# mLSTM rows turned by VectorE in 32x32 squares, with the value group ahead of the query-key group

## The edit

The 18 transpositions per head go from TensorE, with their banks. VectorE turns the rows instead, in 32x32 squares. A square of partitions 32i to 32i+31 (features) becomes one on partitions 32q to 32q+31 (tokens), so each instruction reads one quadrant of partitions and writes one, and treats all tiles of it together. Values: 32 turns per head, two behind each of units 8 to 23 of the group after the value group. Keys: 32 turns per head, four behind each of units 10 to 17.

So that values stand when the recurrence begins, the value group now comes first and the query-key group second. The recurrence's hooks then lie in the next head's value group. Values are split in units 25 (ScalarE) and 26 (VectorE) of the query-key group, decayed keys in units 21 and 22 of the recurrence. The doubling of the values by GpSimd goes; that of the keys stays for the scores. The turned rows take the memory of the low parts (`vraw` is `vtl`, `kraw` is `kwl`, `vdup` is `vth`), and `klast` gets room that the doubled values had.

```diff
+V_TURNS, V_FIRST, V_SPLIT = 32, 8, 25
+K_TURNS, K_FIRST, K_SPLIT = 32, 10, 21
...
+        pv = ExitStack()
+        keep(pv)("kwh_", [P, 4, DQK])
+        kraw = keep(pv)("kraw", [P, 2, DQK])
+        vdup = keep(pv)("vdup", [P, 3, DV])
+        vraw = keep(pv)("vraw", [P, 3, DV])
+        pv.close()
...
# ScalarE
+            def v_hi(h):
+                act.wait_ge(v_turned, V_TURNS * (h + 1))
+                for t, a, z in ((0, 0, P), (1, 0, P), (2, 0, 64)):
+                    nc.scalar.copy(vth[a:z, t, :], vraw[a:z, t, :]).then_inc(vth_d, 1)
+                nc.scalar.copy(vth[64:P, 2, :], vdup[64:P, 2, :]).then_inc(vth_d, 1)
...
+                    if k == K_SPLIT:
+                        act.wait_ge(wt_m, h + 1)
+                        act.wait_ge(k_turned, K_TURNS * (h + 1))
+                        for t in range(4):
+                            src = kraw[:, t, :] if t < 2 else klast[:, :]
+                            nc.scalar.activation(kwh[:, t, :], src, ACT.Copy, scale=wtmp[:, t:t + 1]).then_inc(kwh_d, 1)
...
# VectorE
+            def turn_v(h, n):
+
+                if n == 0:
+                    dve.wait_ge(ml_r, 4 * h + 2)
+                    for b in (1, 3):
+                        dve.wait_ge(free[b], use("ml", b, 0, h - 1) + 1 if h else use("ml0v", b) + 1)
+                i, q = n % 4, (n // 4) % 4
+                rs, fs = squares(q, i)
+                if n < 16:
+                    src = mvT[fs, :, 0:2 * P].rearrange("p e (t n) -> p t e n", t=2)[:, :, :, rs]
+                    dst = vraw[rs, 0:2, :].rearrange("p t (e n) -> p t e n", e=4)[:, :, :, fs]
+                else:
+                    at = LAST + SQUARE * (q % 2)
+                    src = mvT[fs, :, at:at + SQUARE]
+                    dst = (vraw if q < 2 else vdup)[rs, 2, :].rearrange("p (e n) -> p e n", e=4)[:, :, fs]
+                nc.vector.transpose(dst, src).then_inc(v_turned, 1)
...
+            def v_hooks(h):
+                def hooks(k):
+                    if V_FIRST <= k < V_FIRST + V_TURNS // 2:
+                        for n in range(2):
+                            turn_v(h, 2 * (k - V_FIRST) + n)
+                    if k == V_SPLIT + 1:
+                        for t, n in enumerate((P, P, 64)):
+                            dve.wait_ge(vth_d, 4 * h + t + 1)
+                            tt(vtl[0:n, t, :], vraw[0:n, t, :], vth[0:n, t, :].bitcast(f32), ALU.subtract)\
+                                .then_inc(vtl_d, 1)
+                return hooks
...
+                    if K_FIRST <= k < K_FIRST + K_TURNS // 4:
+                        if k == K_FIRST:
+                            dve.wait_ge(ml_r, 4 * h + 4)
+                        for n in range(4):
+                            turn_k(h, 4 * (k - K_FIRST) + n)
...
# TensorE
-                        qk_ready(h)
-                        pe.wait_ge(dup_d, 2 * h + 2)
-                        fill(phase, 6, 0, i)
-                        for t in range(2):
-                            for d in range(2):
-                                ins = tr(bank[6][:, 256 * t + P * d:256 * t + P * d + P],
-                                         mkT[:, d, TOK[t][0]:TOK[t][0] + P], ident)
-                        ins.then_inc(full[6], 1)
...
                     if k == 3:
+                        qk_ready(h)
+                        pe.wait_ge(dup_d, h + 2)
                         fill(phase, 5, 0, i)
...
-                    if k == 8:
-
-                        pe.wait_ge(dup_d, 2 * h + 3)
-                        for t, b, nth in ((0, 6, 1), (1, 7, 1), (2, 4, 1)):
-                            fill(phase, b, nth, i)
-                            apart()
-                            for e in range(4):
-                                ins = tr(bank[b][:, P * e:P * e + P], ml_keys(mvD[:, e, :], t), ident)
-                            ins.then_inc(full[b], 1)
...
             for h in range(0, 3):
-                group(U_ML + 2 * KT + h * (2 * KT), "ml", 0, h, 0, mlstm("ml", h, h), queries=2)
-                group(U_ML + 3 * KT + h * (2 * KT), "ml", 1, h, 0)
+                group(U_ML + 2 * KT + h * (2 * KT), "ml", 0, h, 0, mlstm("ml", h, h))
+                group(U_ML + 3 * KT + h * (2 * KT), "ml", 1, h, 0, queries=2)
```

More of the change, by code:

```diff
@@ L586, in get_state, with between @@
                 if h:
-                    sp.wait_ge(free[7], use("ml", 7, 4, h - 1) + 1)
+                    sp.wait_ge(free[7], use("ml", 7, 2, h - 1) + 1)
                 sp.dma_start(n0row[:, :], state_n[0, ds(h, 1), :]).then_inc(n0_in, 16)
             def ml(b0, h):
[L591 to L599, removed]
+                group(b0, OFF_MV + h * DV, between=lambda n: turn_rows("step", 6, 7) if n == 3 and h == 0 else None)
+                def between(n):
                     if n == 2 and h == 0:
                         for e in range(2):
-                            sp.wait_ge(free[5], use("ml0qk", 5, 2 + e) + 1)
+                            sp.wait_ge(free[5], use("ml0v", 5, 2 + e) + 1)
                         sp.dma_start(mask[:, :], mlmask).then_inc(mask_in, 16)
@@ L611, in values @@
                         sp.dma_start(m_s.rearrange("a h -> h a"), rows["mrow"][:, NT - 1:NT]).then_inc(m_out, 16)
-                group(b0 + KT // 2, OFF_MV + h * DV, between=values)
+                for n in range(KT // 2):
+                    s = n % RAW_SLOTS
+                    for q in range(2):
+                        dst = raw[:, s, 512 * q:512 * q + 512].rearrange("p (s c) -> p s c", s=2)
+                        load(b0 + KT // 2 + n, s, dst, w_qk_t[:, 2 * n + q, :, ds(h * DQK, DQK)])
+                    between(n)
             for h in range(0, ML_HEADS):
@@ L1428, in mv_scale, with squares, turn_k @@
                     tt(mvT[:, ct, :], mvT[:, ct, :], rB[:, :], ALU.mult).then_inc(ml_r, 1)
-            qk_evict("ml0qk", 0, 0)
+            def squares(q, i):
+                return slice(SQUARE * q, SQUARE * q + SQUARE), slice(SQUARE * i, SQUARE * i + SQUARE)
+            def turn_v(h, n):
[13 more added lines that the diff above has]
+                nc.vector.transpose(dst, src).then_inc(v_turned, 1)
+            def turn_k(h, n):
+                i, q = n % 4, (n // 4) % 4
+                rs, fs = squares(q, i)
+                if n < 16:
+                    src = mkT[fs, :, 0:2 * P].rearrange("p d (t n) -> p t d n", t=2)[:, :, :, rs]
+                    dst = kraw[rs, :, :].rearrange("p t (d n) -> p t d n", d=2)[:, :, :, fs]
+                else:
+                    at = LAST + SQUARE * (q % 2)
+                    src = mkT[fs, :, at:at + SQUARE]
+                    dst = klast[rs, :].rearrange("p (d n) -> p d n", d=2)[:, :, fs]
+                nc.vector.transpose(dst, src).then_inc(k_turned, 1)
+            def v_hooks(h):
[9 more added lines that the diff above has]
+                return hooks
+            mv_evict("ml0v", 0, 0, 0)
             R = rows
@@ L1984, in _ @@
                 kv_units(j + 1, "step", j, attention("step", j, j))
[L1985 removed]
+            group(U_ML, "ml0v", 0, 0, 0, attention("ml0v", 0, 7), turn=(0, 1, 3, 2))
             def row_hooks(k):
```

187 lines of the change are left out of this document (83 added, 104 removed), and 6 rows, old and new, of the table PHASES.

## The computation

```python
q = heads(mq, ML_DQK)                       # ML_DQK = 256
k = heads(mk, ML_DQK) * (ML_DQK ** -0.5)
v = heads(mv, ML_DV)                        # ML_DV = 512
...
qk = einsum('bhtd,bhsd->bhts', q, k) * exp(D - m[..., None])
num = w_inter[..., None] * einsum('bhtd,bhde->bhte', q, C0) + einsum('bhts,bhse->bhte', qk, v)
den = w_inter * einsum('bhtd,bhd->bht', q, n0) + qk.sum(axis=-1)
h = num / maximum(abs(den), exp(-m))[..., None]
...
C1 = decay[..., None, None] * C0 + einsum('bhs,bhsd,bhse->bhde', ws, k, v)
n1 = decay[..., None] * n0 + einsum('bhs,bhsd->bhd', ws, k)
```

## Baseline

| | |
|---|---|
| median of 3 runs | 2028.53 us (2028.37 to 2028.76) |
| the profiled execution's own time | 2028.54 us |
| its span, first to last instruction | 2026.7 us |
| TensorE busy | 2014.1 us (99%) |
| VectorE busy | 1113.5 us (55%) |
| ScalarE busy | 905.0 us (45%) |
| GpSimd busy | 181.2 us (9%) |

### Its profile

How to read it: one execution, slowest core, us unless ns; L and a number is a source line. 1 busy time by engine, 2 the same in 40 slices (tenths; PEclk the granted TensorE clock), 3 DMA queues, 4 the chain that set the end, 5 groups by cost and what they waited for, 6 DMA issues and landing times.

```text
span 2026.7 us, 36097 instructions
## 1 busy us (share of the span) xinstructions
PE 2014.1 (99%) x14963; PEld 1983.9 (98%) x14963; DVE 1113.5 (55%) x2017; ACT 905.0 (45%) x1809; POOL 181.2 (9%) x206
## 2 busy tenths in 40 slices
PE   9999999999999999999999999999999999999998
PEld 9999999999999999999999999999999999999998
DVE  5545667777555445454455555444455665555454
ACT  5644455555444334343344444444444554343433
POOL 0001033333200000000000000000000000000000
PEclk9999999999999999999999999999999999999999
DMA  9665543333454454554545556555656566666665
GB/s 251 187 173 153 123 117 100 108 97 114 118 172 141 144 168 126 171 145 137 166 125 177 167 168 172 170 167 168 172 170 167 168 181 195 192 190 191 193 195 140
DMA packets 213819, 323.27 MB, mean 159 GB/s; under 512 B 25104, under 2 KB 89128, under 8 KB 213656
## 3 DMA queue, kind: packets, MB, share of 16 engines
q1 hardware_dynamic: 210408, 317.42, 54.4%
q10 hardware_dynamic: 3248, 3.54, 0.5%
HBM read 310.11 MB, written 9.62 MB: 158 GB/s over the span
## 4 chain that ended last, share of the span: by engine, by line
PE 96%; ACT 2%; DVE 1%; issue 1%; DMA 0%; SPq 0%; ACTq 0%; DVEq 0%
PE bank L1681 30%; PE bank L1685 29%; PE bank L1684 29%; PE bank L1952 1%; PE bank L1917 1%; PE bank L1854 1%; PE bank L1851 1%; PE bank L1853 1%; PE bank L1918 1%; ACT whi L739 1%; ACT rsb L831 0%; PE bank L1706 0%; PE bank L2037 0%; ACT rsb L829 0%; DVE wlo L1134 0%
## 5 line engine op out<-in xcount | busy, mean ns | idle before, releaser
L1134 DVE TENSOR_TENSOR wlo<-raw,whi 128x512 fp32r<-128x512 f32 (+1 forms) x1256 | 818.9, 662 | 855.2 <-ACT whi L739 852.5
L1681 PE MATMUL bank<-xsplit,whi 128*128 128x288 f32 (+2 forms) x4128 | 1219.7, 295 | 0.5 <-DVE wlo L1134 0.5
L1685 PE MATMUL bank<-xsplit,wlo 128*128 128x288 f32 (+2 forms) x4128 | 1211.9, 294 | 0.0
L1684 PE MATMUL bank<-xsplit,whi 128*128 128x288 f32 (+2 forms) x4128 | 1211.7, 294 | 0.0
L739 ACT CAST whi<-raw 128x512 fp32r<-128x512 f32 (+1 forms) x1256 | 706.7, 575 | 960.9 <-PE bank L1685 918.7
L1681 PEld LDWEIGHTS bank<-xsplit,whi 128*128 128x128 f32 (+1 forms) x4128 | 772.9, 187 | 3.4 <-DVE wlo L1134 1.3
L1684 PEld LDWEIGHTS bank<-xsplit,whi 128*128 128x128 f32 (+1 forms) x4128 | 773.1, 187 | 1.6 <-issue 1.0
L1685 PEld LDWEIGHTS bank<-xsplit,wlo 128*128 128x128 f32 (+1 forms) x4128 | 772.5, 187 | 0.0
L1681 PE MATMUL bank<-latents,whi 128*128 128x288 f32 (+1 forms) x352 | 113.4, 322 | 1.9 <-ACT vt L877 0.9
L1684 PE MATMUL bank<-latents,whi 128*128 128x288 f32 (+1 forms) x352 | 107.0, 304 | 0.0
L1685 PE MATMUL bank<-latents,wlo 128*128 128x288 f32 (+1 forms) x352 | 106.8, 303 | 0.0
(11 more groups left out here) (302 smaller groups left out, 1153.5 us busy)
## 6 DMA issues: line engine op xcount, KB each, us to landing
raw<-in_w_in_dram SPq DMA_DIRECT2D x313, 512.0 KB, 3.8
raw<-in_w_out_dram SPq DMA_DIRECT2D x128, 512.0 KB, 3.9
raw<-in_w_in_dram SPq DMA_DIRECT2D x146, 256.0 KB, 3.1
raw<-in_w_q_up_dram SPq DMA_DIRECT2D x48, 384.0 KB, 3.4
raw<-in_w_kv_up_dram SPq DMA_DIRECT2D x16, 512.0 KB, 3.6
xres<-in_x_prompt_dram SPq DMA_DIRECT2D x32, 128.0 KB, 3.8
out_dram<-ytok SPq DMA_DIRECT2D x28, 128.0 KB, 3.5
xt<-in_x_prompt_dram SPq DMA_DIRECT2D x7, 384.0 KB, 8.9
```

The source lines that it names most:

```text
L1134: ins = tt(lo, src, hi.bitcast(f32), ALU.subtract)
L1681: ins = mm(out, w_hi, m_hi, start=start, stop=False, **kw)
L1684: mm(out, w_hi, m_lo, start=False, stop=False, **kw)
L1685: return mm(out, w_lo, m_hi, start=False, stop=stop, **kw)
```

## Forecast, written ahead of the run

TensorE, busy 99% of the span, was taken as the bound. Keys 2.32, values 7.05 and the slow matmul behind them 0.32 us sum to 9.69: 2028.54 - 9.69 = 2018.8 us, range 2017.8 to 2022.0.

## On the chip

The kernel now needs 0.52% less time.

| | before | after |
|---|---|---|
| median of the runs | 2028.53 us | 2017.93 us (2017.52 to 2018.27, 4 runs) |
| ratio, 95% interval | | 0.9948, 0.9936 to 0.9959 |
| span of the profiled execution | 2026.7 us | 2015.9 us |

The account below looks back on a forecast made before the run.

Parts of the forecast that it names:

- What bounds the kernel: Whole kernel: TensorE is busy 99% of the span, VectorE 55%, so only what TensorE issues or waits for counts.
- What goes from TensorE: Heads: key transpositions 2.32 us, value transpositions with their wait 7.05, slow matmul behind the values 0.32; sum 9.69 us.
- the same loss behind unit 1 stays, since the Mh matmul stays: Behind the keys' block at unit 1: the 0.08 us per head lost there was expected to remain.
- The price of a turn: VectorE: 0.42, 0.285 and 0.22 us for 256, 128 and 64 columns; 19.4 us per head, 77 us in all.
- The cover I named: Key turns, units 10 to 13 of the value group: the split's 3.50 us lead hides 0.6 us of VectorE overrun.
- The tightest place: Unit 21 of the head's group: the split's lead of 1.37 us falls to 1.2 us, and nothing is lost.
- What is late next: GpSimd's key tail ahead of the scores behind unit 3: scores begin 0.58 us earlier, leaving 2.6 us.
- The wait: TensorE's wait inside the value transpositions, 0.29 us in the first head, ascribed to ScalarE's key splits standing behind the weights' mask.
- Turns are dear: Rival on VectorE: 32-partition turns cost more than priced; at twice the price 2035.6 us, slower than before; chance 0.04.
- The wait only moves: Rival: TensorE arrives earlier at the weighted sums or scores and waits there; 2026.9 us with 2 us lost a head; chance 0.03.
- The durations count: Rival: each of 72 transpositions saves its full 0.272 us, 19.6 us in all, giving 2008.9 us; chance 0.01.

Follow-up runs that it names:

- That one line: The kernel before, with GpSimd's product of E and the mask waiting until VectorE's multiplication of four weights by the mask has finished: 2026.50 us, ratio 0.9991.

## Afterwards

### Why the prediction was right

- **What bounds the kernel.** Right. Twice as many turns, cheaper turns, a shorter product of the mask: each moved the time only where TensorE's stream moved.
- **What goes from TensorE.** Keys 0.58 forecast, 0.65 measured; values with the matmul behind them 1.79 and 1.79; the last head, with all terms, 2.58 and 2.68. The distance of starts was the price, not the 272 ns of the rows. It is 0.109 us, not the 0.10 of 0.82 / 8, which takes the short step behind the last transposition for a whole one.
- **The term that was mis-sized** is "the same loss behind unit 1 stays, since the Mh matmul stays". The loss of 0.08 us was not that of `Mh`: it was the rest of the last key transposition, and went with it, 0.32 us in four heads. `Mh` costs 0.51 us before and after. The equal 0.08 behind the values was counted, as a loss beside the block and not as a part of it. With 0.45 us spread over the heads' weight matmuls, 0.07 ahead of the first recurrence and the 0.25 by which the stage began earlier, none of them forecast, the two traces differ by 10.8 us; the medians differ by 10.6. The result lies 0.13 us inside the lower end of the range, and the heads are 2.57 to 2.68 us shorter, not 2.3 to 2.4.
- **The price of a turn.** 0.42, 0.285 and 0.22 us were forecast; the rows have 0.434, 0.303 and 0.235, and from start to start it is 0.464, 0.334 and 0.264, since each turn is held for the one before. A value unit takes VectorE 1.65 us, not 1.53, and overruns TensorE's 1.61 by 0.04: the lead of the splits falls from 3.32 us at unit 12 to 3.15 at 16, and stays above 2.6. A key unit takes 2.06, not 1.83. That overruns by 1.5 us in four units, more than twice the 0.6 reckoned, and costs nothing, because TensorE spends units 13 to 15 in sums and denominators (the lead there is over 8 us). The cover I named, 3.5 us of quiet lead, wasn't the one in use.
- **The tightest place.** 1.2 us forecast, 1.21 measured, and by the same mechanism: the inverse comes 0.16 us late for ScalarE, 0.14 in the working. But I read the first head alone. The last had 1.15 us before (not 1.37) and has 0.62 now, below the 1 us that the prediction named as the least anywhere in the heads. Another 0.6 us on the chain would have cost time there first.
- **What is late next.** That nothing else of the recurrence is left at the value splits is true, yet the three low parts (L1482) bring the lead at unit 30 of the query-key group down to 1.22 us, as tight as unit 21. The key tail stands at 635.99 + 0.29 = 636.28 and the scores begin at 639.05: 2.8 us of slack, 2.6 forecast.
- **The wait.** That it came from ScalarE standing behind the weights' mask was right, and shown by the runs; why the mask was late (GpSimd beside it) was not in the prediction. That one line takes the same 2.1 us off the kernel before was missed.
- **The rivals.** *Turns are dear* was excluded by the price and confirmed as a mechanism by the doubled turns: twice the 256-column turns alone take 9.8 us back. *The wait only moves* didn't happen to the change, and did to the values moved by two units. *The durations count* would be 19.6 us; 8.5 went without the wait.

### What to carry to other kernels

Price work on the bounding engine by the distance of starts, and take in the matmul behind the block: a part of the block's last member shows there. The same `Mh` matmul seems to hold the stream for 0.51 or 0.29 us by what follows it, and costs 0.51 both times. For an engine beside it, read two budgets and not the busy share: the lead of what it feeds (its smallest over all repeats, the last one too) and the moment at which it must free a bank; up to there added work is free, beyond it counts in full. Before a wait is engineered away, follow it back to the instruction that is longer than its size explains: here one line on a third engine was worth a fifth of the whole change.

### What the hardware showed that was not expected

- A VectorE product of 128x4 took 1.08 us beside a GpSimd product of 128x512 and 0.15 us without it; GpSimd's own length did not change (1.09 and 1.14 us).
- Turns of 32 partitions that change quadrants start 0.03 us after the one before has ended. Those that stay overlap: 0.20 us apart for a length of 0.26, and a second turn of the same quadrants 0.37 us behind a first of 0.43.
- Between a split and a turn behind it the same shows: 0.72 us from start to start (653.92 to 654.65) where both neighbours of the split are turns, and about 0.6 us in a row of three splits (1.88 us for the three, 0.69 for one).
- A part of what a matmul costs can show as time of the one behind it: the weight matmul behind `Mh` starts 0.29 us after it, is 0.53 us long in place of 0.30 and holds the stream for 0.36 in place of 0.14. The weight matmul behind a block of transpositions starts 0.03 us after the last one and holds for 0.22.
